# Value products of the paged attention issued in groups of four pages, four pages at each place of a turn

## What was changed

In `values_pe` the pages given are taken four at a time: first all waits of the four, then their four products. In the turn on PE, seven calls of `more(6)` become `more(4)`, so that each of the nine places takes four pages; two already did. What is left for `more(NPG)` grows from 14 pages to 28. Number and shape of products, loads and waits stay.

```diff
-        for g in pages:
-            if g == 0:
+        for at in range(0, len(pages), 4):
+            four = pages[at:at + 4]
+            if four[0] == 0:
                 pe.wait_ge(self.w_ready, b + 1)
-            n, c = g % self.RING, 32 * (g % 4)
-            pe.wait_ge(self.v_in[n], 16 * self.loads * b + 16 * (g // self.RING) + 16)
-            pe.matmul(self.T.ps[c:c + H_A, 7, :], wts[:, :, g], self.vp[:, n, :], start=(g < 4), stop=(g >= NPG - 4),
-                      tile_position=(0, c), skip_group_check=True).then_inc(self.v_used, 1)
+            for g in four:
+                pe.wait_ge(self.v_in[g % self.RING], 16 * self.loads * b + 16 * (g // self.RING) + 16)
+            for g in four:
+                c = 32 * (g % 4)
+                pe.matmul(self.T.ps[c:c + H_A, 7, :], wts[:, :, g], self.vp[:, g % self.RING, :], start=(g < 4),
+                          stop=(g >= NPG - 4), tile_position=(0, c), skip_group_check=True).then_inc(self.v_used, 1)
...
                 if walk:
                     state_read(i - 1, 1)
-                more(6)
+                more(4)
                 if local:
                     solve_z(i, 1)
...
                     solve_z(i, 2)
                     key_sums(i + 1)
-                    more(6)
+                    more(4)
                     solve_y(i, 3)
                 if walk:
                     mean(i - 1, o[:, :, :])
-                more(6)
+                more(4)
...
                     solve_z(i, 4)
                     bonus(i + 1)
-                    more(6)
+                    more(4)
                     solve_y(i, 5)
-                    more(6)
+                    more(4)
                     solve_z(i, 5)
                 more(NPG)
```

## The program it belongs to

```
z = q . k * scale + bias                      # per head, over 8192 old keys
u = log_sigmoid(-z);  after = sum of u over later positions
w = exp(log_sigmoid(z) + after)
o = sum over positions of w * v               # the old values
```

```
sa = s @ kk
s  = s * decay - sa (kk * a)^T + v k^T;   o = s @ r
```

## The kernel as it stood

| | us |
|---|---|
| median of 3 runs | 4905.45 |
| the profiled execution | 4911.91 |
| its span, first to last instruction | 4909.5 |
| PE busy in it | 4047.4 (82%) |
| DVE busy in it | 2406.4 (49%) |
| mean granted clock of TensorE | 0.887 |

### One profiled run, no edit

One profiled execution on the slowest core, in us unless ns is written; L12 is line 12 of the kernel. 1 busy time (PEld: TensorE's weight loads), 2 busy tenths in 40 slices (PEclk: granted clock), 3 DMA queues, 4 the chain that ended last, 5 costly groups with the idle time before them and its releaser, 6 DMA issues. The chain is left out here.

```text
span 4909.5 us, 79431 instructions
## 1 busy us (share of the span) xinstructions
PE 4047.4 (82%) x29645; PEld 3363.8 (69%) x29645; DVE 2406.4 (49%) x3151; ACT 1128.4 (23%) x1776; POOL 384.7 (8%) x709
## 2 busy tenths in 40 slices
PE   6786887777777758899989699969899456999999
PEld 6685323333333437899989698857777356999999
DVE  2156878888888432444431244444444343334411
ACT  3211552212122111222220222232222112222300
POOL 0000003222222200000000000000000000000000
PEclk8898998888888859999999899987777578999999
DMA  2153007878788513111112222220110132111122
GB/s 95 69 157 121 26 26 280 280 271 275 272 277 275 180 49 116 52 43 52 43 62 77 86 79 87 86 67 18 36 36 6 46 121 78 46 49 43 47 78 65
DMA packets 214323, 512.08 MB, mean 104 GB/s; under 512 B 32305, under 2 KB 69569, under 8 KB 207546
## 3 DMA queue, kind: packets, MB, share of 16 engines
q1 hardware_dynamic: 155914, 321.58, 20.2%
q0 software_dynamic: 58192, 187.57, 10.7%
HBM read 454.87 MB, written 54.56 MB: 104 GB/s over the span
## 5 line engine op out<-in xcount | busy, mean ns | idle before, releaser
L262 PE MATMUL ps<-ffn_hh,up_wh 128*128 128x344 f32 x2112 | 678.4, 321 | 60.0 <-DVE up_wl L254 60.0
L264 PE MATMUL ps<-ffn_hl,up_wh 128*128 128x344 f32 x2112 | 676.7, 320 | 0.0
L263 PE MATMUL ps<-ffn_hh,up_wl 128*128 128x344 f32 x2112 | 676.0, 320 | 0.0
L262 PEld LDWEIGHTS ps<-ffn_hh,up_wh 128*128 128x128 f32 x2112 | 398.6, 189 | 61.0 <-issue 61.0
L1056 PE MATMUL ps<-pg_v,pg_w 128*8 128x512 f32 x1024 | 343.4, 606 | 78.9 <-DMA pg_v<-in_v_pages 76.3
L263 PEld LDWEIGHTS ps<-ffn_hh,up_wl 128*128 128x128 f32 x2112 | 398.6, 189 | 0.0
L264 PEld LDWEIGHTS ps<-ffn_hl,up_wh 128*128 128x128 f32 x2112 | 398.5, 189 | 0.0
L457 PE MATMUL ps<-down_ah,down_wh 128*128 128x344 f32 x1056 | 343.0, 325 | 31.9 <-DVE down_al L491 18.9
L1117 DVE TENSOR_TENSOR pg_prod<-pg_k,pg_q 128x1024 f32<-128x1024 f32 x256 | 313.2, 1224 | 71.7 <-DMA pg_q<-scratch_pg_q 25.5
L458 PE MATMUL ps<-down_ah,down_wl 128*128 128x344 f32 x1056 | 339.9, 322 | 0.0
L459 PE MATMUL ps<-down_al,down_wh 128*128 128x344 f32 x1056 | 339.9, 322 | 0.0
(11 more groups left out here) (410 smaller groups left out, 7368.0 us busy)
## 6 DMA issues: line engine op xcount, KB each, us to landing
pg_k<-in_k_pages SPq DMA_DIRECT2D x512, 256.0 KB, 4.8
pg_v<-in_v_pages POOLq DMA_DIRECT2D x512, 256.0 KB, 5.0
up_w<-in_w_ff SPq DMA_DIRECT2D x44, 1034.0 KB, 4.8
odd_w<-in_w_odd SPq DMA_DIRECT2D x33, 526.0 KB, 4.0
scratch_odd_rows<-odd_cv POOLq DMA_DIRECT2D x32, 516.0 KB, 4.5
down_w<-in_w_down SPq DMA_DIRECT2D x32, 448.0 KB, 3.4
dn_x<-scratch_odd_rows SPq DMA_DIRECT2D x8, 1536.0 KB, 8.2
scratch_x<-out_x POOLq DMA_DIRECT2D x16, 516.0 KB, 3.0
```

What stands on the lines that cost most here:

```text
L262: pe.matmul(out, wh, xh, start=(k == 0), stop=False)
L263: pe.matmul(out, wl, xh, start=False, stop=False)
L264: mm = pe.matmul(out, wh, xl, start=False, stop=(k == n - 1))
```

## On the chip

The kernel needs nearly the same time, 0.47% more.

The changed kernel takes 4925.24 us (median of five runs, 4919.62 to 4937.9), the kernel before 4905.45: a ratio of 1.0047, interval 1.0026 to 1.0067, about 20 us slower and just short of the 0.5% that the prediction took as the mark. The direction and the place are those of the prediction, at nearly twice its +10.6 us.

A forecast was written before the change was run, and what follows sets the result against it. DVE was taken to set the period in turns 1 to 6. Terms -0.4 + 10 + 2 + 2 - 3 = +10.6 us on the median of 4905.45 gave 4916; range 4882 to 4945, the forecast's own 4902 to 4935.

The forecast's parts named there:

- query, six turns: DVE's wait for the next query, beside xs rows issued later: +1.7 us a turn, +10 in six; bounds 0 and 28.
- keys, six turns: Later value loads crowd the key pages at the turn's tail: +0.3 us a turn, +2 in six turns.
- state's products: DVE's wait for PE at a turn's second state step, shortened by four products behind one wait: -0.4 us.
- start of turn 7: The last turn's start has less cover for the late value products, so 0.6 to 3.3 us show: +2 taken.
- stream of turn 7: Value stream of the last turn, where it sets the end, gets shorter: -3 us; bounds -6 and +4.
- the end of the stream: Last value products of a turn, with 28 pages left for the end, finish 14 to 16.7 us later.
- The later of the two walks: Value stream followed at half clock: 1.90 us a group, round trip 11.7, last group 16.7 us later.
- The cover: Waiting at a turn's start that absorbs the late end: ACT's 15.55 us in turns 1 to 6, PE's 13.37 in turn 7.
- the warm start: Rival: PE still at full clock for the sums at a turn's start, DVE's waits shrink: -14 us, 4891; chance 0.14.
- Late keys: Rival: at the turn's tail the key ring runs dry and DVE stands: 4938 us, at 335 GB/s 4963; chance 0.18.
- The stream as the bound: Rival: the turn hangs on the value products, 11 us a turn saved, 80 in all: 4825 us; chance 0.08.
- The four-page wait: In the value stream, one wait per four pages saves PE time, holds back three pages, doesn't starve POOL in turn 7: -0.4 us.

The follow-up runs named there:

- small rows: One of 14 tiles of xs rows loaded in turns 1 to 7: in the changed kernel ratio 1.0047, in fours at the old places 1.0020.
- POOL held back: Changed kernel; in turns 1 to 6 POOL waits until the query has landed, then loads the xs rows, then the value pages: ratio 1.0016.
- ones at the new places: Against the kernel before: every place takes four pages, 28 left for the end, but each product waits for its own page: ratio 1.0050.
- fours at the old places: Against the kernel before: one wait for up to four pages, but places keep 6, 4, 4 and six times 6 pages: ratio 1.0038.

## Review

### Why the prediction was right, and where its sizes were off

**The bound.** Right. DVE's busy time in a full turn didn't move (110.1 and 109.5 us), PE's shorter products brought nothing, and the second query buffer took 23.5 us from the kernel before, where the view of waits had 25.5. From the changed kernel it took about 21 of 40.7, since other waits came up behind the query.

**The sum.** From the first sums to the last fold, waits of the profiled executions, after less before:

| term | predicted | measured |
|---|---|---|
| query, six turns | +10 | 40.7 - 25.5 = +15.2 |
| keys, six turns | +2 | 0.3 - 0.8 = -0.5 |
| state's products | -0.4 | 14.5 - 8.8 = +5.7 |
| sums | 0 | 12.3 - 16.0 = -3.7 |
| start of turn 7 | +2 | bias to sums 13.6 - 5.1 = +8.5 |
| stream of turn 7 | -3 | sums to fold 93.4 - 94.9 = -1.5 |
| sum | +10.6 | +23.7, seen 23.6 |

The direction follows from the wait that was named, the query's. That the total stayed within the range is in part luck: the query, turn 7's start and the state's products each cost 5 to 6.5 us more than forecast, while keys and sums cost 2.5 and 3.7 less. The upper end of the forecast's own range, 4935, is also lower than its bounds add up to (4905 - 0.4 + 28 + 2 + 7 = 4942); the measured time lies within either.

**The query: right wait, wrong neighbour, too small.** The step priced a page landing in a full DMA, 5.1 to 5.2 us, so +1.7 a turn, and named the xs rows. It landed in 5.8, and the runs with small rows and with POOL held back show that it is the value pages there: the rows go out 2.6 to 4.7 us behind the query, and not ahead of it. That the price was near for another neighbour is luck too. The error behind it is in the end of the stream.

**The end of the stream: later than walked.** The prediction had 14 to 16.7 us. From the sums to the fold it is 1378.47 - 1264.43 = 114.0 us in place of 1352.64 - 1259.17 = 93.5: 20.5. The last z solve came as walked (71.5 us after the sums, 76.7 before). Behind it a round trip of two groups took 12.0 to 12.8 us, by the products' starts, where 10.8 and 11.7 were reckoned. (The walk's tenth and eleventh group are, counted from the first place, the eleventh and twelfth; its sum isn't touched by that.) The clock is part of it; the tail of a turn in windows of the changed kernel:

```profile
1460.00:1470.00 10.00, 6.42 (x80) 3.63 (x80) 9.08 (x13) 0.60 (x1) 2.69 (x5) 0.67 0.88 277
1470.00:1480.00 10.00, 1.91 (x8) 0.17 (x8) 9.16 (x9) 0.00 (x0) 3.76 (x7) 0.50 0.92 280
1480.00:1490.00 10.00, 3.82 (x16) 0.35 (x16) 9.24 (x9) 0.00 (x0) 3.76 (x7) 0.50 0.97 337
1490.00:1500.00 10.00, 3.81 (x16) 0.34 (x16) 9.38 (x8) 0.00 (x0) 3.22 (x6) 0.50 1.00 364
```

From 1470 on, bursts of 1.91 us with 3 to 6 us between them run at a granted clock of 0.50, the lower of the two levels; at the higher a burst took 1.05. The Trainium skill, "TensorE: Matmul & The Clock Gate", section "HAM oscillation — how this bites in real kernels", says that products in short bursts between waits on transfers start at the slow clock each time; the trace agrees with 0.50. The later of the two walks was the nearer one, and still 4 us short. What the rest is made of wasn't tried apart.

**The cover.** Right in turns 1 to 6 for ACT: its 15.55 us were used up and DVE didn't wait for it; only with the query gone do 2.3 us a turn show. What a late fold alone costs there through PE stays open (see POOL held back). For turn 7 the cover of 13.4 us was right and the end mis-sized: +2 was for an end 14 to 16.7 us later. The fold came 1.7 us ahead of the bias in place of 23.4, so 21.7 later, which less 13.4 is 8.3, nearly the +8.5 measured; DVE stood 8 us for the functions:

```profile
1638.51 0.69 DVE L1133 TENSOR_TENSOR pg_zb<-pg_z,vecs_sb 128x512 f32<-128x512 f32 x1
...
1645.32 0.64 ACT L1088 ACTIVATE pg_tmp<-pg_zb 128x512 f32<-128x512 f32 x1
...
1647.32 0.69 DVE L1138 SCALAR_TENSOR_TENSOR pg_sp<-pg_zb,pg_tmp 128x512 f32<-128x512 f32 x1 [8.11 <-ACT pg_tmp L1090]
```

**State and sums.** The -0.4 had the wrong sign: the second state step, without a wait in most turns before, waited 0.65 to 2.5 us in four of the six, and the first waited 3.7 in one turn where it had taken 1.4. In two of the six turns PE was at full clock for the sums (granted 1.00 from 1392.6 to 1394.6, against 0.50 from 1133.7 to 1137.5) and DVE's wait there fell from 2.7 to 0.9: the warm start, in part, as one of the rivals had it. Why the state's products came later wasn't tried.

**The rivals.** Late keys: not in the changed kernel (0.3 us), though in the kernel of ones at the new places. The stream as the bound: refuted. Against DVE's bias the fold came 20 us later, and the turn, from bias to bias, grew by 2.8 on average (126.4 to 129.2); and a second query buffer, which leaves the value stream as it was, made the kernel before 23.5 us faster. The four-page wait as the rival cause of its own, which the prediction had priced at nothing but PE's saving, was real: alone it moved the fold by some 10 us. That is the step that was missing. The walk let each group start when its pages were in, but compared it with a kernel in which pages are used one by one and their slots come free one by one. With eight slots and groups of four, POOL would stand until a whole group is through; that is my reading of the 10 us, and POOL's timeline bears it out. The first and the last of the 56 loads of a turn behind the first eight, in the changed kernel:

```profile
1281.85 0.55 POOL L1081 DMA_DIRECT2D pg_v<-in_v_pages  x1 [26.05 <-issue]
...
1370.40 0.54 POOL L1081 DMA_DIRECT2D pg_v<-in_v_pages  x1 [0.62 <-issue]
```

That is 88.6 us, where 55 steps of 1.16 are 63.8: POOL stood some 25 us for slots. In the same turn of the kernel before, from 1276.63 to 1346.55, it stood 6, with fours at the old places 15 and with ones at the new places 23. So the group wait alone adds some 9 us of standing, the new places alone some 16, both together some 19. A longer ring, which would test it, wasn't tried.

### What to carry to other kernels

Before shortening work on an engine that isn't the bound, ask what stands behind its end on the queues: here a later end met mostly idle time on the engines, and most of its price, 15 of 24 us, came through the loads that went out beside a small one that the bounding engine waited for. When such a load sits on the path, buffer it twice before tuning anything around it: 0.5% here, from one buffer of 2 KB a partition, and another 0.45% from laying two units of the bound's own work over its waits. And a wait for a group of pages isn't free where single pages kept a short ring moving: time it by itself.

### What the runs showed of the hardware

A 256 KB transfer issued by SP landed in 3.6 us (median of six) where POOL had no page and no full rows under way beside it, and in 5.5 to 5.8 beside loads that POOL had issued just before or with it. While it was under way the DMA engines moved 186 and 195 GB/s in two turns of the kernel before, and 319 and 360 in two of the changed kernel. The Trainium skill, "DMA: Bandwidth & Descriptors", section "Issuing engines are not separate DMA queues", says that transfers of all issuing engines share the same DMA engines and interleave; the trace agrees with these landing times.
